# Seven turns of an expert loop written out in TensorE's program

### What does this kernel compute?

```python
def moe_swiglu(h, router, w1, w3, w2):
    probs = jax.nn.softmax((h @ router).astype(F32), axis=-1)
    top_p, top_i = lax.top_k(probs, TOP_K)          # 2 of 8
    ...
    for e in range(N_EXPERTS):                      # 8
        out = out + combine[..., e:e + 1].astype(h.dtype) * swiglu(h, w1[e], w3[e], w2[e])
    return out
```

### Which lines change?

The loop statement of TensorE's program becomes a Python loop. The builder then writes the body of `expert` seven times one behind the other, with `it` a constant in each, so there is no counter in a register, no arithmetic for the values of the waits, and no branch back. Order and operands of all products stay as they are. The loops of the other engines stay, and so does the loop at line 1359.

```diff
-            with pe.Fori(0, NE - 1) as it:
+            for it in range(NE - 1):
                 expert(it)
             expert(NE - 1, True)
```

### Where does the old version spend its time?

The page is one execution under the profiler, slowest core; times in us unless marked ns, Lnnn a source line. Parts: engine busy times, 40 slices in busy tenths (PEclk is TensorE's granted clock), DMA queues, the critical chain, the costliest instruction groups (busy, mean ns, idle before and its releaser), DMA issues.

```text
span 1623.8 us, 48798 instructions
## 1 busy us (share of the span) xinstructions
PE 1538.8 (95%) x22735; PEld 1147.2 (71%) x22735; DVE 408.5 (25%) x697; ACT 331.6 (20%) x560; POOL 27.5 (2%) x43
## 2 busy tenths in 40 slices
PE   7999999999999989998998998998998998999997
PEld 4976899898789878766666666666665765666664
DVE  2465444445755943000000000000000000000113
ACT  2445334334755434000000000000000000000010
POOL 0000000000010100000000000000000000000100
PEclk9999999999999999999999999999999999999999
DMA  9497397767485139999999999999998999999980
GB/s 363 157 335 292 107 370 259 270 214 260 158 315 188 55 130 328 389 395 344 365 392 345 363 394 343 380 396 349 338 402 341 373 399 345 365 389 376 387 363 28
DMA packets 157085, 501.75 MB, mean 309 GB/s; under 512 B 8991, under 2 KB 15310, under 8 KB 144590
## 3 DMA queue, kind: packets, MB, share of 16 engines
q1 hardware_dynamic: 146926, 477.96, 77.5%
q0 software_dynamic: 4560, 16.26, 2.8%
q10 hardware_dynamic: 5392, 4.28, 0.8%
HBM read 485.60 MB, written 12.87 MB: 307 GB/s over the span
## 4 chain that ended last, share of the span: by engine, by line
PE 62%; issue 3%; DVE 1%; ACT 1%; DMA 0%; DVEq 0%; ACTq 0%; POOLq 0%
PE banks L746 59%; PE banks L1289 2%; PE banks L1240 0%; DVE ring L2069 0%; ACT hT L1396 0%; DMA out<-arena 0%; PE banks L1139 0%; DMA arena<-in_state_hgrn 0%; DVE arena L2273 0%; PE banks L1103 0%; ACT arena L1750 0%; ACT L1673 0%; DVE arena L2083 0%; ACT arena L1594 0%; ACT ring L1615 0%
## 5 line engine op out<-in xcount | busy, mean ns | idle before, releaser
L746 PE MATMUL banks<-pieces,arena 128*32 128x256 f32 (+1 forms) x17664 | 896.6, 365 | 44.5 <-issue 44.4
L746 PEld LDWEIGHTS banks<-pieces,arena 128*32 128x32 f32 x17664 | 588.8, 112 | 341.0 <-issue 53.4
L1701 ACT ACTIVATE arena<-banks 128x768 f32<-128x768 f32 (+1 forms) x32 | 23.4, 731 | 673.5 <-PE banks L746 673.5
L2219 DVE TENSOR_TENSOR arena<-arena,banks 128x768 f32<-128x768 f32 (+1 forms) x32 | 27.3, 854 | 481.5 <-PE banks L746 481.5
L2227 DVE COPY arena<-banks 128x768 f32<-128x768 f32 (+1 forms) x32 | 27.4, 858 | 407.1 <-PE banks L1289 407.1
L746 PE MATMUL banks<-input_high,dense_high 128*128 128x256 f32 x352 | 100.9, 287 | 0.1
L746 PE MATMUL banks<-input_low,dense_high 128*128 128x256 f32 x352 | 99.5, 283 | 0.0
L746 PE MATMUL banks<-input_high,dense_low 128*128 128x256 f32 x352 | 99.5, 283 | 0.0
L1944 DVE TENSOR_TENSOR dense_low<-ring,dense_high 128x1024 fp32r<-128x1024 f32 x66 | 79.6, 1223 | 17.3 <-ACT dense_high L1498 17.2
L746 PEld LDWEIGHTS banks<-input_high,dense_high 128*128 128x128 f32 x352 | 67.4, 191 | 8.9 <-issue 8.9
L1498 ACT CAST dense_high<-ring 128x1024 fp32r<-128x1024 f32 x66 | 68.6, 1047 | 8.4 <-PE banks L746 8.1
(11 more groups left out here) (267 smaller groups left out, 1347.1 us busy)
## 6 DMA issues: line engine op xcount, KB each, us to landing
pieces<-in_moe_w SPq DMA_DIRECT2D x336, 1024.0 KB, 7.4
ring<-in_w_ada SPq DMA_DIRECT2D x24, 2048.0 KB, 12.4
ring<-in_ffn_w SPq DMA_DIRECT2D x15, 2048.0 KB, 11.6
ring<-in_hg_w_f SPq DMA_DIRECT2D x4, 2048.0 KB, 18.4
expert_rows<-arena POOLq DMA_DIRECT2D x13, 512.0 KB, 10.4
ring<-in_mla_w_o SPq DMA_DIRECT2D x2, 2048.0 KB, 18.5
ring<-in_hg_w_i SPq DMA_DIRECT2D x2, 2048.0 KB, 7.6
ring<-in_hg_w_q SPq DMA_DIRECT2D x2, 2048.0 KB, 7.7
```

The source lines that it names most:

```text
L746: return pe.matmul(o_, lhsT=l, rhs=r, start=start, stop=stop, skip_group_check=True)
L1701: act.activation(e_silu[:, 0:width], gate_place[:, 0:width], ACT.Silu).then_inc(esilu, 1)
L2219: dve.tensor_tensor(e_hid[:, 0:width], e_silu[:, 0:width], up_place[:, 0:width], ALU.mult).then_inc(ehid, 1)
```

### What were the times without the change?

| | |
|---|---|
| median of 3 runs | 1622.75 us (1619.89 to 1624.51) |
| the profiled execution's own time | 1625.64 us |
| its span, first to last instruction | 1623.8 us |
| mean granted clock of TensorE | 0.985 of full speed |
| TensorE busy | 1538.8 us (95%) |
| data moved | 501.75 MB, mean 309 GB/s |

### What happened to the run time?

Faster: a run takes 1.5% less time than it did.

The changed kernel takes 1597.51 us (median of 4 runs, 1595.25 to 1600.53) against 1622.33 before (4 runs): ratio 0.9849, 95% interval 0.9825 to 0.9872, 24.8 us less. The forecast was 32.7 us less, 1590, in a range from 1575 to 1601.

A forecast was written before the change was run, and what follows sets the result against it. TensorE, busy 95% of the span, was taken as the bound, stopped by late program fetches. Per expert 114.2 us plus 2.3 pauses plus 1.0 half clock makes 117.5 against 123.0; six times 5.5 is 33 us less: 1590, range 1575 to 1601.

The forecast's parts named there:

- The branch: Between looped experts: six branches back of about 6.03 us each stop TensorE 4.93 us; straight code removes these stops.
- The pauses: In each new entry's 128-wide stretch: TensorE waits at block edges for the next program block, 2.3 us an expert.
- rival A: At expert entries: fetches fully hidden, no pauses, four of six edges cost nothing; 53 to 57 us gain, 1566 to 1570; chance 0.06.
- The half clock: After an entry's pause: TensorE at half speed, about 1.4 us, two chances in three, so 1.0 us an expert.
- A whole straight expert: Each newly straight expert: 114.2 us plus pauses and half clock, 117.5 against 123.0 in the loop.
- Moved work and weights: Weight loads are asked for 5.5 us earlier per expert, 375 GB/s; the DMAs don't take the gain back.
- D: In the 256-wide stretches: fetches become too slow there too, at 8 us a fetch 60 us slower, 1650; chance 0.02.
- C: At every entry: slow fetches, 2.2 us per edge, half clock always; gain 15 to 24 us, 1599 to 1608; chance 0.12.
- my own case: Six new straight entries with pauses and some half clock: 24 to 38 us less, 1585 to 1599; chance 0.55.
- B: New entries all like expert 0's, without half clock: gain 38 to 50 us, 1573 to 1585; chance 0.22.
- E: The stop belongs to the expert's start, not the branch, and moves to the new code: 1622; chance 0.03.
- Some 189 blocks again: TensorE's instruction fetches: about as many program blocks as before, since the loop's body was fetched anew each turn.

The follow-up runs named there:

- e5: Against the kernel before: a hardware loop of three turns with two experts each, then experts 6 and 7 straight; 1603.9 us, ratio 0.9875.
- e6: Changed kernel plus a two-turn hardware loop around one extra 128x128 product ahead of each of experts 1 to 7; 1599.42 us, ratio 0.9844 to the kernel before.
- e8: Kernel before, its loop kept, with weight transfers cut to an eighth of each piece after the first 14; 1587.44 us, ratio 0.9778.
- e1: The changed kernel measured again on another occasion, no edit; 1595.75 us, ratio 0.9848 to the kernel before.
- e7: Changed kernel with weight transfers cut to an eighth of each piece after the first 14; 1561.46 us, ratio 0.9618 to the kernel before.
- e3: Changed kernel with the 512-wide part last and its narrow pairs alternating with wide down products in units of 48; 1581.47 us, ratio 0.9741 to the kernel before.

### Why the prediction came out as it did

- **The branch.** Right: a taken branch back to a block that is gone, 6.0 us, of which TensorE stands for 4.9. e5 (two returns, two stops), e6 (near branches, nothing) and e8 (3.3 us in light traffic) show it; in the profile after there is no stop over 2.5 us.
- **The pauses.** Right in kind, wrong in size: this is the step that missed. I took 2.3 us for an entry. In the profile after they sum to 3.81, 4.37, 3.18, 2.97, 4.14 and 2.04 us at the entries of experts 1 to 6, 3.4 on average (1.31 + 2.50 for the first). 1.1 us too little, six times, is 6.7 us. The profiled execution missed its forecast by 7.9 us (1600.5 against 1592.6): the six experts took 10.0 more, 6.7 by pauses and 3.3 by the half clock, and 2.1 came back outside them. "Issue" of TensorE came to 26.1 us where I had said about 17. The error was in the sample: I averaged over expert 0 and over loop experts, whose first edge comes soon after the branch. The one straight entry out of another expert in the trace of before, expert 7's with 2.96, was the row to go by, and still 0.5 short. The list also left out two loop experts, 2 with 0.67 + 1.94 us and 3 with no pause. And I counted two whole blocks in a narrow stretch where three edges are what counts; of the six edges of experts 0 and 7 three cost nothing, not four as rival A has it.
- **The half clock.** I gave it two chances in three, 1.0 us. The profile after has it at each of the six entries, some 1.5 us each, e1's at two of six with nearly the same pauses. It isn't a cost that an entry has or hasn't, but one that an execution may have. 1.0 us was a fair mean of the two, which is luck: it rested on one entry of two. Of the sign that I had named for a wrong prediction, a half clock at every entry and longer than 3.4 us, the first half came true.
- **A whole straight expert.** 117.5 us forecast, 119.2 measured, 118.0 in e1; the bound "all like expert 7", 118.5, was the better forecast (27 us, against 24.8 measured).
- **Moved work and weights.** Right: no wait for weights, and no gap in a wide stretch at 385 GB/s, so D falls. Its sum was wrong besides: 105 edges at 0.9 us are 94 us, less 33 that is 61 us slower, 1684 us and not 1650. C named slow fetches at every entry and the half clock always, which is what the profiled execution did, with pauses of 3.4 us in place of its 6. The 24.8 us lie between its 15 to 24 and the 24 to 38 of my own case, at the lower edge of mine.
- **Rivals A, B and E.** A fell on the result, but e7 shows what it stood for: with fetches quick enough there are no pauses, and straight code runs in 1561 us. B had the gain too high. E fell.
- **"Some 189 blocks again".** 180, and 184 in e5 with its two returns. 22735 pairs in 180 blocks are 126 each, nearer to 128 than the 120 that I read. I take it that a loop also fetches the block behind its end in each turn and doesn't use it, which is argued, not shown.

### What carries over to other kernels?

Look at how long a loop's own branch takes in the rows of its line: tens of ns on the engines with short bodies, 6 us on TensorE with a body of 17 blocks. Writing such a loop out is worth the stop and what follows it, less the pauses that straight code has of its own. In straight code, look for gaps that nothing ended at equal distances in instructions; they are paid where instructions are short, and mixing short with long ones, here narrow with wide products, takes part of them away (1595.8 us in e1, 1581.5 in e3). In the loop that same mixing gained nothing.

### What did the hardware show beyond that?

A block of the program (16.4 KB, 128 pairs) takes 3.3 us to come with light traffic and some 6 us with the DMAs at full load. Its packet moves for about 1 us in both; the difference, about 2.6 us, passes before the packet starts. The half clock of 3.4 us came after pauses of 2.0 to 2.5 us at all six new entries in one execution and at two of the six in another, with the same program. After a stop of 5 us with wide products behind it, at least 5.5 us ran at half clock.
